# Constant products on TensorE in five of its waits

### What is the reference?

```python
mod = silu(c) @ w_mod + b_mod                      # shift, scale, gate; the same for the context
h   = rms_norm(x, norm1_w) * (1 + sc1) + sh1
hc  = rms_norm(ctx, norm1_w) * (1 + mc[1]) + mc[0]
q, k, v, g, f = split_proj(h @ w_in)
s_f, s_b = retention_state(kc, vc, a_f), retention_state(flip(kc), flip(vc), a_b)
o   = bidir_retention(rope(q), rope(k), v, a_f, a_b, s_f, s_b)     # scores, probs, outputs
y   = (sigmoid(h @ w_bg) * [ret_readout(o, g), fourier_mix(f)]) @ w_out
x   = x + g1 * y
x   = x + g2 * conv_ffn(rms_norm(x, norm2_w) * (1 + sc2) + sh2)
# second block: RWKV-7 and mLSTM branches, a merge, then a PEER layer of 16384 experts; a last norm
```

### What was edited?

TensorE issues products of constants (float32, 128x128 by 128x256) into a bank that nothing reads before it is written anew, in five places. Eleven stand at the very start, on a slice of `h_tmp` that VectorE now clears first; seven behind the modulation columns; nine ahead of the wait for `kw_ready`; eight behind the wait for `state_sb`; four behind the norm's sums.

```diff
+            pe.wait_ge(S["dch"], 1)
+            for _ in range(11):
+                mm(ps[:, 0, 0:256], h_tmp[:, 0, 0:P], h_tmp[:, 0, :], start=True, stop=True)
             pe.wait_ge(S["c_silu"], 1)
...
             mod_columns(3).then_inc(S["mod_cols"], 1)
 
+            def idle_products(bank, count, a=ones, b=pc[:, 0:256]):
+
+                for _ in range(count):
+                    mm(ps[:, bank, 0:256], a, b, start=True, stop=True)
+
...
+            idle_products(4, 7)
             fm_pages("q", 2, h, ("h_hi", 0), ("h_ready", 0))
...
             fm_page(PAGE["bg"], TURN["bg"], h)
 
+            idle_products(3, 9)
             pe.wait_ge(S["kw_ready"], 1)
...
             scores(0)
             pe.wait_ge(S["state_sb"], 2)
+            idle_products(2, 8)
             pe.wait_ge(S["qdec"], 2)
...
             x_norm(0)
+            idle_products(4, 4)
             fm_pages("up", 22, h, ("h_hi", 16), ("h_new", 0))
...
+            dv(V.memset(h_tmp[:, 0, :], 0.0))
             dve.wait_ge(S["lg_ready"], 1)
```

### What does the profiler show before the change?

The page is one execution under the profiler, slowest core; times in us unless marked ns, Lnnn a source line. Parts: engine busy times, 40 slices in busy tenths (PEclk is TensorE's granted clock), DMA queues, the critical chain, the costliest instruction groups (busy, mean ns, idle before and its releaser), DMA issues.

```text
span 1739.3 us, 32542 instructions
## 1 busy us (share of the span) xinstructions
PE 1662.5 (96%) x12576; PEld 1517.4 (87%) x12576; DVE 1159.9 (67%) x2124; ACT 805.1 (46%) x1223; POOL 99.0 (6%) x124
## 2 busy tenths in 40 slices
PE   8899889999999999988999889999999999999997
PEld 1799878999999999887888777899999999999996
DVE  0656554677765778646598998666666666666665
ACT  1433345466644575523312994444444444444443
POOL 0000000012210000120034000000000000000000
PEclk9899889999999999998999999999999999999999
DMA  8567321554554434302333014555555555555553
GB/s 325 219 248 265 121 97 49 194 184 176 188 176 164 151 143 145 122 3 98 121 137 131 31 44 165 183 184 193 188 179 187 193 187 179 190 193 182 181 191 109
DMA packets 38538, 278.94 MB, mean 160 GB/s; under 512 B 4400, under 2 KB 4528, under 8 KB 5040
## 3 DMA queue, kind: packets, MB, share of 16 engines
q1 hardware_dynamic: 35136, 254.82, 40.9%
q0 software_dynamic: 2304, 16.78, 2.5%
q10 hardware_dynamic: 1008, 6.05, 0.9%
HBM read 276.58 MB, written 1.05 MB: 160 GB/s over the span
## 4 chain that ended last, share of the span: by engine, by line
PE 86%; DVE 7%; ACT 3%; issue 2%; DMA 1%; DVEq 0%; SPq 0%; POOL 0%; ACTq 0%; POOLq 0%
PE ps L448 86%; DVE piece L1666 2%; DMA ring<-in_stream 1%; ACT piece L1184 1%; DVE pconst_sb L2358 1%; DVE cols L2358 1%; DVE late L2358 0%; ACT arena L1218 0%; DVE arena L1716 0%; DVEq L2358 0%; ACT L1214 0%; DVE arena L1756 0%; DVE xres L1945 0%; DVE hctx_lo L1760 0%; DVE arena L1806 0%
## 5 line engine op out<-in xcount | busy, mean ns | idle before, releaser
L448 PEld LDWEIGHTS ps<-h_r,piece 128*128 128x128 f32 x5664 | 707.0, 194 | 27.8 <-issue 18.0
L448 PE MATMUL ps<-h_r,piece 128*128 128x256 f32 x5664 | 716.6, 286 | 12.9 <-DVE piece L1666 6.5
L1666 DVE TENSOR_TENSOR piece<-ring,piece 128x1024 fp32r<-128x1024 f32 x434 | 533.6, 1237 | 266.8 <-ACT piece L1184 266.6
L1184 ACT ACTIVATE piece<-ring 128x1024 fp32r<-128x1024 f32 x432 | 452.5, 1056 | 381.8 <-PE ps L448 368.8
L448 PE MATMUL ps<-piece,late_r 128*128 128x512 f32 x1536 | 370.1, 391 | 1.4 <-DVE late_r L2380 1.4
L448 PEld LDWEIGHTS ps<-piece,late_r 128*128 128x128 f32 x1536 | 281.1, 188 | 55.4 <-issue 1.8
L2375 DVE TENSOR_TENSOR late<-late,arena 128x256 f32<-128x256 f32 x113 | 72.1, 638 | 117.5 <-ACT late L1624 117.5
L1624 ACT ACTIVATE late<-ps 128x256 f32<-128x256 f32 x113 | 43.5, 385 | 200.5 <-PE ps L448 200.5
L448 PE MATMUL ps<-arena,ring 128*128 128x256 f32 x480 | 110.5, 379 | 1.6 <-DVE arena L1733 1.6
L448 PE MATMUL ps<-arena 64*64 64x64 f32 (+6 forms) x904 | 84.8, 313 | 16.4 <-DVE arena L2141 5.1
L448 PEld LDWEIGHTS ps<-arena,ring 128*128 128x128 f32 x480 | 88.1, 190 | 12.3 <-issue 2.0
(11 more groups left out here) (317 smaller groups left out, 1697.3 us busy)
## 6 DMA issues: line engine op xcount, KB each, us to landing
ring<-in_stream SPq DMA_DIRECT2D x240, 1024.0 KB, 4.8
arena<-in_mod POOLq DMA_DIRECT2D x16, 1024.0 KB, 5.6
arena<-in_const ACTq DMA_DIRECT2D x1, 2256.0 KB, 8.9
arena<-in_const ACTq DMA_DIRECT2D x1, 1648.0 KB, 8.3
xres<-in_xT SPq DMA_DIRECT2D x1, 1024.0 KB, 10.1
arena<-in_xT SPq DMA_DIRECT2D x1, 1024.0 KB, 12.1
arena<-in_subk ACTq DMA_DIRECT2D x1, 1024.0 KB, 5.0
out<-arena SPq DMA_DIRECT2D x2, 512.0 KB, 2.7
```

The costliest lines, as they stand in the source:

```text
L448: mm_last[0] = nc.tensor.matmul(*args, **kw)
L1184: A(piece[:, 0, c % 3], ring[:, p % RING, s], ACT.Copy).then_inc(S["hi_ready"], 1)
L1666: TT(piece[:, 1, c % 3], ring[:, p % RING, s], piece[:, 0, c % 3].bitcast(F32), ALU.subtract).then_inc(S["lo_ready"], 1)
```

### How long did it take before?

| | |
|---|---|
| time, median of 3 runs | 1739.54 us (1735.06 to 1743.36) |
| profiled execution | 1741.1 us, span 1739.3 us |
| mean granted clock of TensorE | 0.978 |
| TensorE busy | 1662.5 us, 96% of the span |
| VectorE busy | 1159.9 us, 67% |
| ScalarE busy | 805.1 us, 46% |
| share of TensorE in the chain that ended last | 86% |
| moved by DMA | 278.94 MB, 160 GB/s over the span |

### What was expected?

TensorE was taken to bound the kernel, busy 96% of the span. Terms 0.7 + 2.4 + 2.7 + 3.4 + 2 + 1.7 = 12.9 us, less one for growing waits, gave 1728 us, range 1720 to 1738.

### Did it help?

The kernel needs nearly the same time, 0.48% less.

The changed kernel takes 1730.39 us (median of 7 runs, 1727.27 to 1732.14) against 1739.16 us before (1734.11 to 1743.36). The ratio is 0.9952, with a 95% interval of 0.9935 to 0.9969: 8.8 us faster, where 11.5 us were forecast. The profiled execution has a span of 1725.5 us and a mean granted clock of 0.991, against 1739.3 us and 0.978. It is one of the quicker executions, so its 13.8 us overstate the gain.

The account below looks back on a forecast made before the run.

Parts of the forecast that it names:

- the launch: Eleven products at kernel start end near 8.3 us: 2.1 us lost, 2.8 gained from fast products, net 0.7 us.
- the states: Nine products at the wait for the states: 2.7 us from 199 to 204 us, perhaps 3.4 from 211 to 222 us.
- Columns: Behind the modulation columns, about 6 us at half speed release the next weight piece about 2.4 us sooner, carried through VectorE.
- the low stretch farther on: Low clock from 211 to 222 us, which follows no wait; its shrinking was to give perhaps 3.4 us.
- Scores and norm: Scores give about 2 us, since VectorE is nearly the limit there; norm gives 1.7 us, from 360 to 365 us.
- waits that grow: One us taken off the whole sum, for waits that grow when TensorE comes earlier.

Follow-up runs that it names:

- the kernel with one late product for sixteen: Changed kernel with each of the two runs of sixteen one-column products (late modulation columns) replaced by one sixteen-column product, leaving out part of the computation: 1722.69 us, ratio 0.9899.
- the second trace: Trace from running the changed kernel once more, with no edit, beside the kernel before on the same chip: 1729.82 us against 1739.67, ratio 0.9942.

### Why was the forecast right in direction and 2.7 us too large?

**Main cause.** The kernel gained because TensorE kept its high clock through four waits. Before, the clock was 0.50 or close to it behind the waits at the modulation columns, the states, the scores and the norm; after, it is 1.00 there. The stages that hold those places fall by 2.7, 3.5, 2.5 and 1.5 us, the same in three traces with these products. Filling the same waits for about the same time with one-column products, and none at launch, gave 1739.22 us against 1739.67 us for the kernel before (ratio 0.9992, interval 0.9980 to 1.0003). The Trainium skill, in TensorE: Matmul & The Clock Gate, Part 1, says that "the default state is throttled, and activity releases the throttle". The traces agree where TensorE stood idle; but with one-column products in the waits it was never idle for more than 0.54 us and the clock fell to 0.50 as well, so a busy instruction stream alone was not enough here.

**The odds.** The forecast gave 0.65 to a gain of more than 0.5% and 0.32 to one within it. The measured ratio of 0.9952 lies just within, and its interval (0.9935 to 0.9969) reaches to both sides. Two terms of the sum were too large, the launch and the states.

**Launch: wrong.** The forecast let eleven products end near 8.3 us, cost 2.1 us and return 2.8 us. They ended at 8.1 us, and the products behind them did run at the high level (7.03 us for the first pair of pages instead of 9.87 before and 9.63 without the launch products). But this stage is paced by its weight pages: the second pair started at 16.81 us before and at 16.90 us after, with a wait of 1.75 us in front in place of 0.79. The stage ended 0.5 and 0.8 us later in two traces. With the launch products alone left out the kernel took 1726.8 us against 1729.82 (the intervals overlap), and that stage ended 0.4 to 0.7 us sooner. The step that failed was to sum TensorE's durations without the page wait in the middle. The later end is mostly a second wait for a page near 42 us, 0.56 and 0.64 us long against 0.17 before and none without the launch products. But the kernel with one late product for sixteen has the same launch products and no such wait there, and its stage ended at 47.01 us. Whether the launch products cause that wait stays open.

**Columns: right.** 2.4 us were forecast for the stretch behind the modulation columns and 2.7 measured (22.05 to 19.37 us). The path was the one named: the first q page ends sooner, ScalarE and VectorE make the next weight piece sooner (VectorE's wait is 0.60 us instead of 3.28), and VectorE's whole queue moves up. TensorE still waits 3.4 us in front of the first k piece, and there the clock falls again, to 0.50 from about 67 to 70 us.

**States: mechanism right, both stretches mis-sized.** The forecast gave 2.7 us to the low stretch right behind the wait for the states and 3.4 us to the low stretch farther on, 6.1 in all; the stage gave 3.5. Behind the wait TensorE had worked only 4.0 us at the low level (granted clock 0.60 over the 5 us from 199 us), so no more than 2.0 us could come back, and the state products (64 instructions) took 3.71 us instead of 5.65, 1.9 less. The later stretch had been taken for a late result of the wait. It stands behind the run of sixteen one-column products and came back there in both traces of the changed kernel, with about 3.4 us at the low level instead of 6.8, so this part of the stage gave 1.6 us and not 3.4. It was as short in all three traces with wide products at the states and 6.8 us long in both traces without, so the halving may belong to the change; why is not shown.

**Scores and norm: right.** 2 and 1.7 us forecast, 2.5 and 1.5 measured. VectorE was nearly the limit at the scores, as forecast: its decay and probability steps had gaps of 0.65 and 1.63 us before, the larger one behind a step of ScalarE that itself stood behind a wait of 4.79 us for TensorE, and run from 229.0 to 246.5 us without a gap after.

**What the sum left out.** The stage between the first k piece and the states gave 3.6 us in one trace and 0.5 in the other of the same kernel, by a fall of the clock near 135 us that came in one and not in the other. The forecast summed to 12.9 us, less one for waits that grow: launch +0.7, columns 2.4, states 6.1, scores 2, norm 1.7. Measured in the second trace: launch -0.8, columns 2.7, the stage up to the states 0.5, states 3.5, scores 2.5, norm 1.5, and -0.4 in all the rest, 9.5 us in total, which is its span (1739.3 - 1729.8). That the median gain of 8.8 us came this near to 11.5 rests on luck in part: a fall like the one near 135 us is worth 3.1 us either way.

### What carries over to other kernels?

Where TensorE bounds a kernel and a wait of a few microseconds is followed by a low granted clock, constant products that end just before the wait does can give back part of the half-clock stretch. Their shape matters: products of 256 columns did it here, and one-column products that filled about the same time gave nothing. In a stage that is paced by transfers even the wide ones gave nothing, so look for a wait on a page between the place and the stage's end before counting the faster products. Price a low stretch by the time that TensorE works in it, halved, and not by its whole length.

### What did the runs show of the hardware that was not expected?

- A busy TensorE can lose its clock. Behind sixteen one-column products (32 instructions in 3.6 to 4.7 us, with no idle time) the clock was at its low level for 3.3 to 6.9 us in eight of ten cases, and in one kernel it fell at 133 us in one trace and not in another.
- The same happened around four products of 512 columns that use only 4 of the 128 rows. In the second trace of the changed kernel TensorE had no idle time around them, and the clock fell while they ran:

```profile
624.84 4.94 PE L448 MATMUL ps<-arena 4*128 4x512 f32 x8
629.70 4.52 PE L448 MATMUL ps<-piece,h_r 128*128 128x256 f32 x20
```

```profile
628.00:632.00 4.00, 4.00 (x13) 0.50 0.65 248
```

The clock fell at this place in all five traces of kernels with added products, also in the one with a single late product for sixteen narrow ones. In the kernel before it stayed at 1.00 there, and the same four products took 3.67 us. So a low stretch without a wait is not tied to one-column products. The one shown has 6.8 us at the low level, an estimated 3.4 us lost, in a part of the kernel that the forecast did not count.

- The granted clock column reads 1.00 at launch while 512-column instructions start 0.85 us apart, twice their later pitch of 0.43 us; the pitch tells the level there.
- The same eleven launch products took 6.99 and 7.31 us in two traces of one kernel, and 7.83 us in the kernel with one late product. The Trainium skill, in TensorE: Matmul & The Clock Gate, Part 1, says that the number of slow products at the start varies between runs of one kernel; the different durations agree with that.
